# Low parts of split float32 weights written over the raw ring pieces, with six high buffers and a split lead of five

**Profiler page.** One profiled execution on the slowest core, in us unless ns is written; L12 is line 12 of the kernel. 1 busy time (PEld: TensorE's weight loads), 2 busy tenths in 40 slices (PEclk: granted clock), 3 DMA queues, 4 the chain that ended last, 5 costly groups with the idle time before them and its releaser, 6 DMA issues.

```text
span 1445.9 us, 18908 instructions
## 1 busy us (share of the span) xinstructions
PE 1401.9 (97%) x7202; PEld 1178.6 (82%) x7202; DVE 1129.1 (78%) x929; ACT 884.6 (61%) x693; POOL 6.1 (0%) x26
## 2 busy tenths in 40 slices
PE   6999999989989999999999999999999999999995
PEld 5989999978778888888888888888888888888884
DVE  5774554477578889888888988888898888889885
ACT  5433433345346777677667767766676677667763
POOL 0010000000000000000000000000000000000000
PEclk9999999999979999999999999999999999999998
DMA  9755555532389999999999999999999989999930
GB/s 329 254 177 191 187 192 184 196 131 88 138 311 353 343 351 342 358 354 327 358 345 348 345 357 354 320 363 346 350 340 360 357 323 358 345 350 343 358 128 31
DMA packets 194191, 418.70 MB, mean 290 GB/s; under 512 B 8544, under 2 KB 40800, under 8 KB 194144
## 3 DMA queue, kind: packets, MB, share of 16 engines
q1 hardware_dynamic: 192992, 415.30, 81.2%
q10 hardware_dynamic: 1152, 2.76, 0.5%
HBM read 416.99 MB, written 1.05 MB: 289 GB/s over the span
## 4 chain that ended last, share of the span: by engine, by line
PE 94%; DVE 4%; issue 1%; ACT 1%; DMA 0%; DVEq 0%; ACTq 0%
PE bank L1107 86%; PE bank L1362 2%; PE bank L1394 2%; DVE w_lo L676 1%; PE bank L1116 1%; PE bank L1281 1%; PE bank L1400 1%; PE bank L1401 1%; PE bank L1302 0%; DVE xn L708 0%; DVE newton L696 0%; DVE w_lo L846 0%; DVE rstd L698 0%; PE bank L1290 0%; DMA h<-in_x 0%
## 5 line engine op out<-in xcount | busy, mean ns | idle before, releaser
L846 DVE TENSOR_TENSOR w_lo<-ring,w_hi 128x2048 fp32r<-128x2048 f32 x336 | 768.3, 2290 | 119.3 <-ACT w_hi L529 117.9
L529 ACT CAST w_hi<-ring 128x2048 fp32r<-128x2048 f32 x336 | 642.4, 1912 | 206.7 <-PE bank L1107 206.7
L1107 PE MATMUL bank<-w_hi,gT_hi 128*128 128x512 f32 x896 | 358.8, 400 | 0.0
L1107 PE MATMUL bank<-w_hi,gT_lo 128*128 128x512 f32 x896 | 354.5, 396 | 0.0
L1107 PE MATMUL bank<-w_lo,gT_hi 128*128 128x512 f32 x896 | 354.4, 395 | 0.0
L1107 PEld LDWEIGHTS bank<-w_lo,gT_hi 128*128 128x128 f32 x896 | 168.6, 188 | 40.4
L1107 PEld LDWEIGHTS bank<-w_hi,gT_lo 128*128 128x128 f32 x896 | 168.8, 188 | 38.2
L1107 PEld LDWEIGHTS bank<-w_hi,gT_hi 128*128 128x128 f32 x896 | 168.7, 188 | 38.1
L676 DVE TENSOR_TENSOR w_lo<-ring,w_hi 128x2048 fp32r<-128x2048 f32 x56 | 128.1, 2290 | 84.0 <-ACT w_hi L447 83.9
L1107 PE MATMUL bank<-w_hi,eT_hi 128*128 128x512 f32 x448 | 177.9, 397 | 1.4 <-DVE eT_lo L1009 1.4
L1107 PE MATMUL bank<-w_lo,eT_hi 128*128 128x512 f32 x448 | 177.3, 396 | 0.0
(11 more groups left out here) (197 smaller groups left out, 1104.5 us busy)
## 6 DMA issues: line engine op xcount, KB each, us to landing
ring<-in_od_exp_wg SPq DMA_DIRECT2D x112, 1024.0 KB, 6.0
ring<-in_od_exp_wu SPq DMA_DIRECT2D x112, 1024.0 KB, 6.4
ring<-in_od_exp_wd SPq DMA_DIRECT2D x112, 1024.0 KB, 5.4
ring<-in_ev_ffn_wg SPq DMA_DIRECT2D x11, 1024.0 KB, 5.4
ring<-in_ev_ffn_wu SPq DMA_DIRECT2D x11, 1024.0 KB, 5.5
ring<-in_ev_ffn_wd SPq DMA_DIRECT2D x11, 1024.0 KB, 5.0
ring<-in_ev_w_in SPq DMA_DIRECT2D x10, 1024.0 KB, 12.3
ring<-in_od_w_qkv SPq DMA_DIRECT2D x5, 1024.0 KB, 5.2
```

Of the source, the lines that this page charges most:

```text
L529: nc.scalar.copy(w_hi[:, (FRONT + q) % SPLITS, :], ring[q % RING][:]).then_inc(hi_ready, 1)
L846: nc.vector.tensor_tensor(w_lo[:, (FRONT + q) % SPLITS, :], ring[q % RING][:], w_hi[:, (FRONT + q) % SPLITS, :].bitcast(F32), ALU.subtract ...
L1107: ins = mm(dst, fixed, moving, start=start and i == 0, stop=stop and i == 2)
```

**Old kernel.**

- median of 3 runs: 1447.1 us (1447.06 to 1451.45)
- profiled execution, span: 1445.9 us
- PE busy: 1401.9 us (97%)
- DVE busy: 1129.1 us (78%)
- ACT busy: 884.6 us (61%)
- moved by DMA: 418.70 MB, mean 290 GB/s

**Computes.**

```python
def moe_swiglu(xn, router_w, wg, wu, wd):
    logits = jnp.dot(xf, router_w)
    top_vals, top_idx = lax.top_k(logits, TOP_K)
    gates = jax.nn.softmax(top_vals, axis=-1)
    ...
    def expert_block(args):
        xb, e = args
        return (jax.nn.silu(xb @ wg[e]) * (xb @ wu[e])) @ wd[e]
    y_rows = lax.map(expert_block, (x_rows, block_expert)).reshape(n_rows, D)
    y = jnp.zeros((N, D), xn.dtype).at[row_token].add(y_rows * row_gate[:, None])
```

**Modification.** Each low part is written into the memory of its raw piece, under a second name (`low_a`, `low_b`) in fp32r; the buffers of `w_lo` are gone and `w_hi` has six. A raw slot is now loaded again only when PE has used the piece (`piece_used`). AHEAD goes from 3 to 5, and the places in an expert's program up to which ACT and DVE split are moved. PE also waits for `ey_hi_ready` ahead of the scatter.

```diff
-SPLITS = 3
+SPLITS = 6
 RING_A = 7
 RING = 14
-AHEAD = 3
+AHEAD = 5
...
-    ring_a = [sb(f"ring{s}", [P, PIECE]) for s in range(RING_A)]
+    raw_a = ExitStack()
+    ring_a = [sb(f"ring{s}", [P, PIECE], F32, raw_a) for s in range(RING_A)]
+    raw_a.close()
+    low_a = [sb(f"low{s}", [P, PIECE], F32R) for s in range(RING_A)]
     w_hi = sb("w_hi", [P, SPLITS, PIECE], F32R)
-    w_lo = sb("w_lo", [P, SPLITS, PIECE], F32R)
...
-    ring_b = [sb(f"ring{s}", [P, PIECE]) for s in range(RING_A, RING)]
+    raw_b = ExitStack()
+    ring_b = [sb(f"ring{s}", [P, PIECE], F32, raw_b) for s in range(RING_A, RING)]
+    raw_b.close()
+    low_b = [sb(f"low{s}", [P, PIECE], F32R) for s in range(RING_A, RING)]
     ring = ring_a + ring_b[2:] + ring_b[:2]
+    low = low_a + low_b[2:] + low_b[:2]
...
     def lo(p, nk):
-        return w_lo[:, p % SPLITS, :].rearrange("p (k n) -> p k n", k=nk)
+        slot = low_a[p % RING_A] if p < FRONT else low[(p - FRONT) % RING]
+        return slot[:].rearrange("p (k n) -> p k n", k=nk)
...
             if p >= RING_A:
-                sp.wait_ge(lo_ready, p - RING_A + 1)
+                sp.wait_ge(piece_used, p - RING_A + 1)
...
             if wait is not None:
-                sp.wait_ge(lo_ready, wait)
+                sp.wait_ge(piece_used, wait)
...
# ACT, expert_block
                 if j:
-                    expert_his(b, at, g + 4)
-                    at = g + 4
+                    expert_his(b, at, min(g + 2 + AHEAD, EP))
+                    at = min(g + 2 + AHEAD, EP)
                     hidden_hi(b * EU + j)
-                expert_his(b, at, min(up + 4, EP))
-                at = min(up + 4, EP)
+                expert_his(b, at, min(g + 2 + AHEAD, EP))
+                at = min(g + 2 + AHEAD, EP)
                 act.wait_ge(piece_used, b * EP + (FRONT + g + 2))
                 nc.scalar.activation(e_a[:], bank[2 * (j % 2)][:], ACT.Silu).then_inc(e_silu, 1)
+                expert_his(b, at, min(up + 2 + AHEAD, EP))
+                at = min(up + 2 + AHEAD, EP)
...
# DVE, split_lo and expert_lo
-                nc.vector.tensor_tensor(w_lo[:, p % SPLITS, :], ring_a[p % RING_A][:],
+                nc.vector.tensor_tensor(low_a[p % RING_A][:], ring_a[p % RING_A][:],
...
-            nc.vector.tensor_tensor(w_lo[:, (FRONT + q) % SPLITS, :], ring[q % RING][:],
+            nc.vector.tensor_tensor(low[q % RING][:], ring[q % RING][:],
...
# DVE, expert_block
                 if j:
-                    expert_los(b, at, g + 4)
-                    at = g + 4
+                    expert_los(b, at, min(g + 2 + AHEAD, EP))
+                    at = min(g + 2 + AHEAD, EP)
                     hidden_lo(b * EU + j)
-                expert_los(b, at, min(up + 4, EP))
-                at = min(up + 4, EP)
+                expert_los(b, at, min(up + 2 + AHEAD, EP))
+                at = min(up + 2 + AHEAD, EP)
...
-            expert_los(b, at, EP - 1)
+            expert_los(b, at, EP)
             hidden_lo(b * EU + EU)
-            expert_los(b, EP - 1, EP)
...
# PE, expert_block
                 if j < 2:
+                    pe.wait_ge(ey_hi_ready, n * 2 + (j + 1))
                     pe.wait_ge(ey_lo_ready, n * 2 + (j + 1))
```

**Predicted.** TensorE was taken to bound the kernel where the change acts. 1447.1 us plus 4.4 (routing) plus 11.4 (seven borders) gave 1462.9; front waits might return under 1 us; forecast 1462.5 us, range 1451 to 1467, slower 0.90.

**Outcome.** Change in run time: +1.1%.

| | before | after |
|---|---|---|
| median | 1447.5 us (4 runs, 1447.06 to 1451.45) | 1464.2 us (4 runs, 1463.76 to 1465.65) |
| span of the profiled execution | 1445.9 us | 1462.3 us |
| PE / DVE / ACT busy | 1401.9 / 1129.1 / 884.6 us | 1402.6 / 1120.1 / 873.0 us |

The change makes the kernel slower: ratio 1.011, 95% interval 1.0092 to 1.0127, or 16.7 us. VectorE and ScalarE are busy for less time than before and TensorE for only 0.7 us more, so the time went into waiting.

The account below looks back on a forecast made before the run.

Parts of the forecast that it names:

- no wait that a longer lead could remove: Expert loop: TensorE is busy for all 200 us from 1000 to 1200 us, so deeper splitting has nothing to remove.
- the ring: Loads of weight pieces: 14 pieces are still held ahead of TensorE, so the loads were expected to keep up.
- two extra low parts: Routing, between the two tiles' logits: VectorE does three low parts instead of one, 2 x 2.20 = +4.4 us, once.
- nine low parts and `ey_lo`: Border between experts: packed from 540.47, 21.2 us, so product e_a ends at 562.3 and TensorE waits 1.6 us.
- the scatter, two pieces earlier: Border between experts: the scatter, though two pieces earlier, still finds ey_lo.
- the borders: Seven borders between experts, a TensorE wait of 1.6 us at each: +11.4 us.
- The sum: Whole kernel: 1447.1 + 4.4 + 11.4 = 1462.9 us.
- small front waits: Small waits at the front of the kernel: may give back under 1 us.
- the strongest way to no slowdown: Border: TensorE's work leaves more room, product needs only 1.6 us less; routing alone leaves 1451.5 us; within 0.3% had 0.07.
- VectorE does catch up: After the border between experts: VectorE catches up, as it has 13% spare.

**Why the prediction was right, and where its sizes were a little off.**

The main cause of the measured 16.7 us is the order of work on VectorE. The lead of five pieces puts low parts of weights that TensorE needs later ahead of two results that it needs sooner. With the lead of five kept and those low parts moved behind the results (in routing with ScalarE's two high parts), the kernel took 1447.9 us, as the kernel before on the same chip (1447.9 us).

- The prediction said that TensorE bounds the expert loop and has no wait that a longer lead could remove. Right: before, TensorE was busy in all of 200 us at full clock, and the kernel with the lead of five and a harmless order is not faster (ratio 1.0008).
- It said that the ring would keep up although raw slots are freed later. Right: with the new memory layout alone the kernel took 1448.0 us, and in the changed kernel the loads moved 344 GB/s in a stretch where they had moved 343.
- It counted two extra low parts between the logits of the two tiles of tokens as 4.4 us, once. Measured in the trace: 4.41 us. With this part undone, on VectorE and ScalarE together, the kernel was 4.6 us less far above the kernel before. The prediction left out ScalarE, which makes the same two pieces' high parts ahead of `xT`: TensorE waits 1.9 us for that instead of 0.7, but its second logits are done by 408.0 us, while VectorE reads them at 411.43, so this wait is hidden behind the other. By these rows some 1.2 us of it should show if only VectorE's part were mended; no run tried this.
- It counted nine low parts and `ey_lo` without a gap between the first low part and the product `e_a`, 21.2 us, and a wait of TensorE of 1.6 us at each of seven borders between experts. Measured: 21.14 us, and seven waits of 1.5 us each.
- It expected the scatter, two pieces earlier, still to find `ey_lo`. Right: TensorE waits for `ey_lo` once, for 1.6 us, before and after.
- It priced the borders at 7 x 1.6 = 11.4 us. The product is 11.2, and the rows it used give 1.66 us each, 11.6 in all. The borders took 11.9, as each is 1.70 us longer. The sum forecast 1462.9 us, the forecast was 1462.5, and the kernel took 1464.2. Of the 1.3 us above the sum 0.4 us is the base, 1447.5 instead of 1447.1 us, 0.5 us the borders, 0.1 us routing, and 0.3 us the difference between the medians (16.7 us apart) and the profiled spans (16.4).
- It expected small front waits to give something back. No such gain shows: the first tile's logits are read at 403.33 us instead of 402.95. In the profiles of four variants of the changed kernel, at full clock there, they are read between 402.2 and 403.2 us, so 0.4 us is no more than scatter.
- It named as the strongest way to no slowdown that the product might be needed 1.6 us later than counted. It did not happen, but a lead of four shows how near it was: with one low part less in routing and one less at each border the product ends 0.6 us before TensorE asks, no border waits, and 1450.6 us are left, 2.6 above the kernel before.

Why the short waits are not paid back here: TensorE has no spare time in the loop, so each delay moves everything behind it. VectorE does catch up within the unit, as it has some 13% spare, and so there is one wait per border and not one per unit. Moving only two low parts behind the product freed just a part of the time: the wait on `e_a` (1.5 us) turned into a wait on `eT_lo` (0.66 us), the low part of the transposed hidden tile, which now stood behind them, and the kernel took 1459.0 us.

The Trainium skill, "PSUM — Partial Sum Buffer", section "Engine vs sequencer instructions", calls the queues of ScalarE and VectorE strict FIFO (first in, first out) and says that matmuls start and complete in program order. The traces agree: at 411.43 us VectorE reads logits that had been ready for over 3 us behind its three low parts, and TensorE stands idle 1.48 us at the transposes of `e_a`, though the low parts of the next pieces are done (the last of nine ends at 566.16 us, the transposes start at 566.82).

**What to carry to other kernels.**

Splitting further ahead on an in-order engine can be paid in latency, even where that engine has 13% spare, as here: list the results that the bounding engine waits for, and count the work that now stands ahead of each from the last point at which the engine was idle. Here each extra low part is 2.20 us. At a border the product was ready 3.8 us before its use (4.5 us less its own 0.68), and VectorE had 1.1 us of gaps on the way to it, 4.9 us in all. Two extra low parts (4.4 us) fit, as the lead of four shows; three (6.6 us) are 1.7 us too many, as the lead of five shows. If a lead is wanted, place the early work behind those results, and follow the packed stretch to its end, since the second customer may be late when the first is served.

**What was not expected of the hardware.**

A wait of TensorE costs more here than its idle time shows. Seven idle times of 1.48 us lengthened the loop by 1.70 us each, and, with two low parts moved behind the product, seven of 0.64 us (4.5 us in all) by 0.96 us each. The timeline of PE at the first border, kernel before and then kernel after, shows where the rest lies:

```profile
560.47 0.40 PE L1107 MATMUL bank<-w_lo,gT_hi 128*128 128x512 f32 x1
560.70 0.60 PE L1394 MATMUL bank<-ident,e_a 128*128 128x128 f32 x4
561.06 0.48 PE L1107 MATMUL bank<-w_hi,gT_hi 128*128 128x512 f32 x1
```

```profile
564.95 0.39 PE L1115 MATMUL bank<-low,gT_hi 128*128 128x512 f32 x1
566.82 0.66 PE L1402 MATMUL bank<-ident,e_a 128*128 128x128 f32 x4 [1.48 <-DVE e_a L1041]
567.23 0.48 PE L1115 MATMUL bank<-w_hi,gT_hi 128*128 128x512 f32 x1
```

From the start of the matmul before the transposes to their start it is 1.87 us instead of 0.23, 1.64 us more: the trace gives that matmul 0.39 us, though the next one follows it after 0.23 where nothing is waited for, so 0.16 us of the delay lie within its modelled end. From the transposes to the next matmul it is 0.41 us instead of 0.36, another 0.05. Together that is 1.69 us. In the second case a scatter matmul starts at 574.49 and the waiting one at 575.55, 0.83 us later than at a pitch of 0.23, though 0.66 us are shown as idle. The matmul after that follows in 0.34 us instead of 0.23, which makes 0.94 of the 0.96 us. The Trainium skill, "Perfetto Trace Analysis", section "Tensor Engine Instruction (MATMUL, LD_WEIGHTS)", says that TensorE's end times are estimated from the instruction's size and the SBUF delay and are not observed. By that, start to start is the safer measure, and the traces here agree.
